# Seven Strassen products for the column pairs of six attention rounds and three merges of a two-block transformer kernel

**Profile.** One profiled execution on the slowest core, in us unless ns is written; L12 is line 12 of the kernel. 1 busy time (PEld: TensorE's weight loads), 2 busy tenths in 40 slices (PEclk: granted clock), 3 DMA queues, 4 the chain that ended last, 5 costly groups with the idle time before them and its releaser, 6 DMA issues.

```text
span 2543.2 us, 28052 instructions
## 1 busy us (share of the span) xinstructions
PE 2520.6 (99%) x11526; PEld 2089.1 (82%) x11526; DVE 1844.6 (73%) x1526; ACT 1302.8 (51%) x1240; POOL 6.2 (0%) x15
## 2 busy tenths in 40 slices
PE   8999999999999999999999999999999999999998
PEld 7888888888888888888888888888888888888886
DVE  5565567888888888866544454555689999999996
ACT  6544555555555555555544453334565555555554
POOL 0000000000000000000000000000000000000000
PEclk9999999999999999999999999999999999999999
DMA  8455446655555555546455555556565555555552
GB/s 281 152 179 182 135 163 202 231 198 200 199 201 198 200 198 200 183 165 215 166 176 172 182 179 186 196 184 198 168 222 195 194 197 199 193 192 195 194 193 93
DMA packets 239615, 480.50 MB, mean 189 GB/s; under 512 B 7632, under 2 KB 7760, under 8 KB 239232
## 3 DMA queue, kind: packets, MB, share of 16 engines
q1 hardware_dynamic: 238496, 474.10, 55.3%
q0 software_dynamic: 992, 4.60, 0.5%
HBM read 476.57 MB, written 2.10 MB: 188 GB/s over the span
## 4 chain that ended last, share of the span: by engine, by line
PE 98%; DVE 1%; ACT 1%; DMA 0%; issue 0%; SPq 0%; DVEq 0%; ACTq 0%
PE acc L609 25%; PE acc L613 25%; PE acc L611 24%; PE misc L613 6%; PE misc L609 6%; PE misc L611 6%; PE misc L642 2%; PE misc L726 0%; PE misc L706 0%; DMA x<-in_x 0%; PE misc L720 0%; PE misc L748 0%; DVE x L1467 0%; PE misc L743 0%; DVE w_lo L1440 0%; ACT w_hi L1013 0%
## 5 line engine op out<-in xcount | busy, mean ns | idle before, releaser
L1440 DVE TENSOR_TENSOR w_lo<-w_raw,w_hi 128x2048 fp32r<-128x2048 f32 x407 | 929.4, 2287 | 330.5 <-ACT w_hi L1013 328.9
L1013 ACT ACTIVATE w_hi<-w_raw 128x2048 fp32r<-128x2048 f32 x407 | 779.2, 1917 | 519.3 <-PE acc L613 395.4
L609 PE MATMUL acc<-w_hi,xt_hi 128*128 128x512 f32 x1456 | 575.9, 396 | 0.4 <-issue 0.4
L613 PE MATMUL acc<-w_hi,xt_lo 128*128 128x512 f32 x1456 | 567.4, 390 | 0.0
L611 PE MATMUL acc<-w_lo,xt_hi 128*128 128x512 f32 x1456 | 566.7, 389 | 0.0
L609 PEld LDWEIGHTS acc<-w_hi,xt_hi 128*128 128x128 f32 x1456 | 273.6, 188 | 58.9 <-issue 2.1
L613 PEld LDWEIGHTS acc<-w_hi,xt_lo 128*128 128x128 f32 x1456 | 273.2, 188 | 57.8
L611 PEld LDWEIGHTS acc<-w_lo,xt_hi 128*128 128x128 f32 x1456 | 273.6, 188 | 55.1
L1440 DVE TENSOR_TENSOR w_lo<-w_raw_more,w_hi 128x2048 fp32r<-128x2048 f32 x101 | 230.9, 2286 | 60.1 <-ACT w_hi L1013 59.7
L1013 ACT ACTIVATE w_hi<-w_raw_more 128x2048 fp32r<-128x2048 f32 x101 | 193.6, 1917 | 155.6 <-PE acc L613 84.6
L609 PE MATMUL misc<-w_hi,xt_hi 128*128 128x512 f32 x640 | 250.2, 391 | 0.0
(11 more groups left out here) (264 smaller groups left out, 3081.2 us busy)
## 6 DMA issues: line engine op xcount, KB each, us to landing
w_raw<-in_w_in SPq DMA_DIRECT2D x136, 1024.0 KB, 5.1
w_raw<-in_w_ffn_up SPq DMA_DIRECT2D x60, 1024.0 KB, 5.1
w_raw<-in_w_up SPq DMA_DIRECT2D x33, 1024.0 KB, 5.2
w_raw<-in_w_out SPq DMA_DIRECT2D x32, 1024.0 KB, 5.1
w_raw<-in_w_down SPq DMA_DIRECT2D x30, 1024.0 KB, 7.3
w_raw_more<-in_w_ffn_up SPq DMA_DIRECT2D x28, 1024.0 KB, 5.0
w_raw<-in_w_ffn_down SPq DMA_DIRECT2D x28, 1024.0 KB, 6.4
w_raw<-in_w_gate SPq DMA_DIRECT2D x27, 1024.0 KB, 5.2
```

The lines of the kernel that those rows point to most:

```text
L609: nc.tensor.matmul(bank, hi[:, j, :], w_hi[:, t % RING, j, :], start=first and j == 0, stop=False, skip_group_check=shared)
L613: end = nc.tensor.matmul(bank, lo[:, j, :], w_hi[:, t % RING, j, :], start=False, stop=last and j == C - 1, skip_group_check=shared)
L1013: nc.scalar.activation(w_hi[:, t % RING], raw_tile(steps[t].slot), ACT.Copy).then_inc(hi_ready, 1)
L1440: nc.vector.tensor_tensor(w_lo[:, t % RING], raw_tile(steps[t].slot), w_hi[:, t % RING].bitcast(F32), ALU.subtract).then_inc(lo_ready, 1)
```

**Starting point.**

| | before |
|---|---|
| median of 3 runs | 2545.1 us (2543.6 to 2545.38) |
| profiled execution, its own time | 2544.77 us |
| its span in the trace | 2543.2 us |
| PE busy | 2520.6 us (99%), 11526 matmuls |
| DVE busy | 1844.6 us (73%) |
| ACT busy | 1302.8 us (51%) |
| DMA | 480.50 MB, mean 189 GB/s |

**Task.**

```python
proj = h @ w_in[l]                                        # first block
qa, ka, va, qb, kb, vb = jnp.split(proj, splits, axis=-1)
...
x = x + jnp.concatenate([ya, yb], axis=-1) @ w_out[l]
x = x + (jax.nn.silu(h @ w_gate[l]) * (h @ w_up[l])) @ w_down[l]
...
proj = h @ w_in[l]                                        # second block
rq, rk, rv, rg, mq, mk, mv, g_ret, g_moba = jnp.split(proj, split_at, axis=-1)
o_ret = jax.nn.silu(rg) * o_ret
merged = jax.nn.sigmoid(g_ret) * (o_ret @ w_ret_up[l]) + jax.nn.sigmoid(g_moba) * (o_moba @ w_moba_up[l])
x = x + merged @ w_out[l]
up = causal_dwconv(h2 @ w_ffn_up[l], conv_w[l], conv_b[l])
a, b = jnp.split(up, 2, axis=-1)
x = x + (jax.nn.silu(a) * b) @ w_ffn_down[l]
```

**Change tried.** In rounds 1, 2, 4, 5, 6 and 7 one pair of column tiles (q and k, in rounds 4 and 5 v and the gate), and in merges 1, 2 and 3 the pair of gates, is computed as in the FFNs: the 8 plain steps of a pair become 11 steps, P1 to P7 of 12 matmuls and four plain ones (G2, G3, U2, U3) of 24. The sums and differences of the activations that the products need are made once more for each block (s_sums, s_lo_piece). The list has 535 steps. Raw tiles keep their 4 slots in the rounds, although B11, B12 and B22 stay in theirs over several steps. The room for the new activation sums comes from the software DMA scratch (16 KB to 1 KB of each partition) and from Y_SLOTS (3 to 2). The steps of the attention's parts are chosen one by one, and the gates of retention and merges go through their silu or sigmoid in a separate pass over SBUF. Round 0 and merge 0 stay plain.

```diff
+ORDER_PAIR = "P1 G2 P5 U2 P3 P6 U3 P7 G3 P2 P4".split()
...
+UNIT_ROUNDS = (1, 2, 4, 5, 6, 7)
+UNIT_MERGES = (1, 2, 3)
...
+def round_order(r):
+    if r not in UNIT_ROUNDS:
+        return tiles_of(*("qkvg" if KIND[r] == "R" else "qkv"))
+    if KIND[r] == "R":
+        return tiles_of("q", "k") + ORDER_PAIR
+    return ORDER_PAIR + tiles_of("v")
+def merge_order(n):
+    gates = ORDER_PAIR if n in UNIT_MERGES else tiles_of("r", "m")
+    return gates + tiles_of("y", "z", n=2) + (tiles_of("D") if n else [])
...
+Unit = namedtuple("Unit", "b_group a_group bank")
+UNITS = {("round", r): Unit(2, 3, 2) if KIND[r] == "R" else Unit(0, 1, 1) for r in UNIT_ROUNDS}
+UNITS.update({("merge", n): Unit(0, 1, 2) for n in UNIT_MERGES})
+UNIT_STEP = {STEP[stage_, name_]: (stage_, name_) for stage_ in UNITS for name_ in ORDER_PAIR}
+SUM_STAGES = [stage_ for stage_, names_ in PROGRAM if "P1" in names_]
...
+def turn_steps(r):
+    if r in UNIT_ROUNDS and KIND[r] != "R":
+        return STEP[("round", r), "v0"], STEP[("round", r), "v2"]
+    return ROUND_T[r] + 6, ROUND_T[r] + 9
+def attention_steps():
+    wide = [ORDER_PAIR.index(name) for name in ("G2", "U2", "P6", "U3", "G3", "P4")] + [11, 12]
+    def early(t0, unit, n):
+        return [t0 + k for k in (wide if unit else range(n))][:n]
+    steps = {0: early(ROUND_T[1], 1 in UNIT_ROUNDS, 7),
+             1: [DOWN_T[0] + k for k in range(4)] + early(ROUND_T[2], 2 in UNIT_ROUNDS, 3),
+             2: early(ROUND_T[3], 3 in UNIT_ROUNDS, 9),
+             3: [ROUND_T[3] + 10 + k for k in range(9)],
+             6: early(ROUND_T[7], 7 in UNIT_ROUNDS, 7),
+             7: early(MERGE_T[0], 0 in UNIT_MERGES, 7)}
+    for r in (4, 5):
+        if r in UNIT_ROUNDS:
+            steps[r] = [STEP[("round", r), name] for name in ("U3", "G3", "P4")]
+            steps[r] += early(ROUND_T[r + 1], r == 5 and 6 in UNIT_ROUNDS, 3)
+        else:
+            steps[r] = [ROUND_T[r] + 12 + k for k in range(4)]
+            steps[r] += early(ROUND_T[r + 1], r == 5 and 6 in UNIT_ROUNDS, 2)
+    return {(r, t): s for r, ts in steps.items() for s, t in enumerate(ts)}
...
 WARM_UP = 14
-Y_SLOTS = 3
+DMA_SCRATCH = 1024
+Y_SLOTS = 2
...
+    def with_products(order, a_weight, a_col, b_weight, b_col, down_weight=None, down_row=0, slots=RING):
         b = len(steps)
         at = {name: b + k for k, name in enumerate(order)}
         where = {"B11": (a_weight, 0, a_col), "B12": (b_weight, 0, b_col),
                  "B21": (a_weight, N, a_col), "B22": (b_weight, N, b_col),
                  "G2": (a_weight, 2 * N, a_col), "G3": (a_weight, 3 * N, a_col),
                  "U2": (b_weight, 2 * N, b_col), "U3": (b_weight, 3 * N, b_col)}
-        where.update({f"D{n}": (up_weight, (i - 1) * N, n * N) for n in range(Q)})
+        where.update({f"D{n}": (down_weight, down_row, n * N) for n in range(Q)})
         release = {"B11": at["P4"], "B12": at["P7"], "B22": max(at["P3"], at["P6"] - 1, at["P7"] - 1),
                    "B21": max(at["P2"], at["P4"] - 1)}
         here = {}
         def need(name):
             if name not in here:
-                here[name] = load(*where[name], release.get(name, at.get(name)), RAW_SLOTS)
+                here[name] = load(*where[name], release.get(name, at.get(name)), slots)
...
+    def block_round(r, weight):
+        cols = [c + r % 2 * N for c in QKV_COL[KIND[r]]]
+        if r not in UNIT_ROUNDS:
+            project(weight, cols)
+        elif KIND[r] == "R":
+            project(weight, cols[:2])
+            with_products(ORDER_PAIR, weight, cols[3], weight, cols[2])
+        else:
+            with_products(ORDER_PAIR, weight, cols[1], weight, cols[0])
+            project(weight, cols[2:])
...
-    base = 16512
...
+    base = DMA_SCRATCH + 128
...
+    stage1_k = place("k_stage1", [P, TOK, N], F32, ph + 16 * KB)
...
+    sa_hi = place("sa_hi", [P, 4, C, P], F32R, ph + 59 * KB)
+    sa_lo = place("sa_lo", [P, 4, C, P], F32R, ph + 67 * KB)
+    sa_sum = place("sa_sum", [P, 4, C, P], F32, ph)
+    a_sum_early = place("a_sum_early", [P, 2 * C, S], F32, ph + 8 * KB)
...
+        def pair_step(t, name, n, forms, s_hi, s_lo, banks, opened, free):
+            def start(*letters):
+                new = [c not in opened for c in letters]
+                for c in letters:
+                    if c not in opened and c in free:
+                        free[c]()
+                opened.update(letters)
+                return new
+            if name in ("G2", "G3", "U2", "U3"):
+                cs = slice(C * int(name[1]), C * int(name[1]) + C)
+                letters = ("beta", "gamma") if name[0] == "G" else ("zeta", "epsilon")
+                late = name[0] == "U" and "U" not in opened
+                def p5_is_copied():
+                    pe.wait_ge(p5_copied, n)
+                products(t, both([banks[c] for c in letters], xt_hi[:, cs], xt_lo[:, cs]), first=start(*letters),
+                         shared=True, between=p5_is_copied if late else None)
+                opened.add(name[0])
+                return
+            letter = {"P1": "alpha", "P6": "alpha", "P7": "alpha", "P5": "epsilon", "P3": "zeta", "P2": "beta",
+                      "P4": "gamma"}[name]
+            new = start(letter)
+            if name == "P6":
+                pe.wait_ge(p1_copied, n)
+            if name == "P7":
+                pe.wait_ge(p6_added, n)
+            if name in S_FORMS:
+                pe.wait_ge(s_lo_done, forms)
+                hi, lo = s_hi[:, S_FORMS[name]], s_lo[:, S_FORMS[name]]
+            else:
+                cs = slice(0, C) if name == "P1" else slice(C, 2 * C)
+                rows = second if name == "P4" else first
+                hi, lo = xt_hi[:, cs, rows], xt_lo[:, cs, rows]
+            products(t, [(banks[letter], hi, lo)], first=new, shared=True)
...
+        def pair_of_columns(stage, after):
+            a_key, b_key = unit_keys(stage)
+            bank = UNITS[stage].bank
+            beta, gamma = pair_banks(pair_of(a_key))
+            zeta, epsilon = pair_banks(pair_of(b_key))
+            banks = {"alpha": misc[:, bank, :], "beta": beta, "gamma": gamma, "zeta": zeta, "epsilon": epsilon}
+            free = {"alpha": lambda: banks_free(("unit", stage)), "beta": lambda: pair_free(a_key),
+                    "zeta": lambda: pair_free(b_key), "epsilon": lambda: pair_free(b_key)}
+            opened = set()
+            for name in ORDER_PAIR:
+                t = STEP[stage, name]
+                pair_step(t, name, nth(stage), s_done(stage), sa_hi, sa_lo, banks, opened, free)
+                after(t)
...
+        def pair_read_by_act(t, name, n, scale, banks, dst_a, dst_b, a_free, b_free):
+            alpha, epsilon = banks
+            if name == "P1":
+                act.wait_ge(tile_used, t + 1)
+                a_free()
+                copy(dst_a[:, 0, :], alpha, scale[:, 0:1]).then_inc(p1_copied, 1)
+            if name == "P5":
+                act.wait_ge(tile_used, t + 1)
+                b_free()
+                copy(dst_b[:, 0, :], epsilon, scale[:, 0:1]).then_inc(p5_copied, 1)
+            if name == "P7":
+                act.wait_ge(tile_used, t + 1)
+                copy(dst_a[:, 1, :], alpha, scale[:, 1:2]).then_inc(p7_copied, 1)
+        def pair_of_columns(t):
+            if t not in UNIT_STEP:
+                return
+            stage, name = UNIT_STEP[t]
+            kind, r = stage
+            scale = rstd[:, 0, :] if kind == "round" and r < 4 else rstd[:, 3, :]
+            alpha, epsilon = misc[:, UNITS[stage].bank, :], acc[:, pair_of(unit_keys(stage)[1]), 1, :]
+            dst_a, dst_b = pair_results(stage)
+            def a_free():
+                if kind == "merge":
+                    act.wait_ge(merged_turned, r)
+                elif KIND[r] == "R":
+                    if r == 4:
+                        act.wait_ge(x_gained, Q)
+                    else:
+                        act.wait_ge(y_normed, r - 2)
+                else:
+                    act.wait_ge(stage_turned, 2 * r)
+                    if KIND[r] == "M":
+                        for h in range(2):
+                            bank_read(act, ("scores", 5, h), h)
+            def b_free():
+                if kind == "merge":
+                    act.wait_ge(merged_ready, r)
+                elif KIND[r] != "R":
+                    act.wait_ge(stage_turned, 2 * r)
+            pair_read_by_act(t, name, nth(stage), scale, (alpha, epsilon), dst_a, dst_b, a_free, b_free)
...
+                            group_read(act, ("round", r, 3))
+                            nc.scalar.activation(ret_g[:], ret_g[:], ACT.Silu).then_inc(ret_gate_done, 1)
...
+        def sigmoid_of_sums(n, j, dst):
+            group_read(act, ("merge", n, j))
+            nc.scalar.activation(dst[:], dst[:], ACT.Sigmoid).then_inc(sigmoid_done, 1)
...
+        def pair_read_by_dve(t, name, n, scale, banks, dst_a, dst_b, read):
```

(175 more changed lines are left out.)

407 lines of the change are left out of this document (193 added, 214 removed).

**Forecast.** The prediction took TensorE to bound the kernel nearly everywhere. From 2545.1 us it took off 23.6 us for matmuls saved and added 7 us for losses in the pairs, giving 2528.5 us, range 2521 to 2541 us.

**Outcome.** The edit hardly moved the run time (+0.49%).

The kernel after takes 2557.18 us (median of 5 runs, 2556.18 to 2557.76) where the kernel before takes 2544.96 us: ratio 1.0049, 95% interval 1.0034 to 1.0064. It is 12.2 us slower, where a gain of 16.6 us was forecast, and outside the range. The execution profiled took 2557.65 us, with a span of 2556.0 us.

The account below looks back on a forecast made before the run.

Parts of the forecast that it names:

- what bounds the kernel, and the saving: TensorE, busy 2520.6 of 2543.2 us; 12 fewer matmuls of 0.2187 us save 2.62 us a pair, 23.6 us over nine pairs.
- 0 to 2 us lost in each pair, 7 us in all: In the nine pairs: estimated loss from VectorE's added work and late raw-tile loads, taken off the 23.6 us saved.
- most in rounds 1, 2, 6 and 7: Where most of the estimated 7 us of losses was expected to fall.
- a balance over a whole round: Rounds, tightest case: VectorE's work with rope and softmax, about 57 of 60 to 62 us, near the limit.
- the tiles made ahead: Around a round's pair: three tiles made ahead, with the plain v steps behind, let VectorE catch up; no separate size.
- the FFNs as evidence: The FFNs run the same eleven steps with TensorE busy 739.55 of 740 us, though with six raw slots.
- the four raw slots: In the pairs: four raw slots against the FFNs' six make some loads late; part of the 7 us lost.
- The sum: Whole kernel: 2545.1 us less 23.6 saved plus 7 lost gives 2528.5 us.
- The strongest other way: Six rounds: VectorE and late raw tiles set the pace, 4 to 5 us more per pair, near 2553 us; slower 0.08.

**Why the prediction was wrong.**

**The main cause.** The kernel became 12.2 us slower, since in five of the nine pairs TensorE waits for results that VectorE and ScalarE make late, mostly small ones of the attention and of the pair itself, in round 4 weight splits too, and since it ran at half its clock for a while after five of these waits. That is 24.0 us of new idle time and about 12 us of slower matmuls (20.5 us at half the clock, up to 10.2 us of it lost) against 23.6 us saved. The main source of the lateness is VectorE's work: without the 36 raw sums (2.28 us each) the kernel took 2539.0 us, 18.2 us less. Without the activation sums ahead of round 4's pair it took 2550.34, with no late loads 2550.85, with the softmax part ahead of the split 2551.61, and with all four at once 2520.12 us. The single gains (18.2, 6.8, 6.3 and 5.6 us) come to 36.9 us, and all together gave 37.1. That the sums agree is chance, as they do not in single stages: in round 1 the single edits gave 2.1, nothing and 3.1 us (the activation sums lie elsewhere), all together 8.7; in merge 1 leaving out the raw sums alone gave 3.8 and the late loads alone 4.6, and both together could give no more than 4.6.

**Right: what bounds the kernel, and the saving.** The saving of 12 matmuls of 0.2187 us, 2.62 us a pair, was forecast; where nothing stalls, it was measured as 2.73 us (round 5) and 2.5 us (merges 2 and 3), and as 2.7 us in each pair with all four causes taken away. Free of stalls, the whole kernel came to 2520.12 us, where the count says 2545.0 - 23.6 = 2521.4.

**Wrong: "0 to 2 us lost in each pair, 7 us in all", "most in rounds 1, 2, 6 and 7".** This is the step that failed. Against 23.6 us saved, 35.8 us were lost (23.6 + 12.2). Stage by stage, against the kernel with all four causes taken away, in which nothing stalls, it is 8.7 us in round 1, 5.8 in round 2, 10.2 in round 4, 7.2 in round 7, 4.6 in merge 1 and 0.7 in round 6 (together 37.2 us, near the 37.1 us by which the two kernels' times differ). The most is lost in round 4, which was not named, and hardly anything in round 6, which was. The estimate had come from a balance over a whole round (57 us of VectorE's work in 60 to 62 us), and from the tiles made ahead, which were to let VectorE catch up. VectorE's side of the balance was right by size (58.96 us measured in round 1). TensorE's side was too short: it left out the small matmuls of the attention, and round 1 takes 73.3 us even where nothing stalls. So there was more slack over the round than the balance said, and five times the loss all the same: the balance isn't what decides. TensorE doesn't wait for the sum of VectorE's work, it waits for given results with a date: the copy of P5 ahead of the second half of U2, the read of P6 ahead of P7, the probabilities ahead of their transposes. Tiles made ahead do not help there, as those results cannot be made ahead. The round with the highest share of VectorE's time (84%, round 6) stalled 0.5 us, and one with 70% (round 7) 4.7.

**Wrong: the FFNs as evidence.** The prediction took it from the FFNs that the eleven steps run with TensorE busy 739.55 of 740 us. There no softmax and no rope stands in the queues between the steps. The FFN's own activation sums stand in its plain steps ahead of the first pair (435 to 440 us of the kernel before), between splits alone, and cost TensorE nothing. In round 2 the copy of P5, 0.7 us long, came 3.9 us late: behind the split of P6 on ScalarE, behind the attention part of the step before, which waited for VectorE's 1/sum, which stood behind a raw sum and a split. Each engine works its queue in order in all these chains. By the Trainium skill, Perfetto Trace Analysis, "Tensor Engine Instruction (MATMUL, LD_WEIGHTS)", VectorE and ScalarE are strict first-in first-out, while TensorE can pull a weight load ahead of matmuls; the chains here agree.

**Not seen: the activation sums of the second block.** The prediction gave them no term. They are 5.1 us of VectorE's time at the end of round 4's k steps and 2.3 us soon after (`a_sum_early`, `sa_sum`, `sa_lo`), between two ropes, the scaling of x and the first raw sum. From 1172 to 1198 us VectorE was busy 25.83 of 26 us and TensorE 19.13. Without these sums round 4 took 96.2 us in place of 103.3. Where round 4 was left plain and the sums stayed, it still lost 2.8 us.

**Half right: the four raw slots.** That some loads come late was forecast, and it takes part in merge 1: the load of G3 starts when U3's split frees a slot, takes 5.06 us, and the read of P6 stands behind G3's split. With U3 and G3 taken from a tile that is there, merge 1 went from 90.7 to 86.1 us. With the late loads kept and the raw sums left out it went to 86.9 us, so the stall needs both. Rounds 1 and 2 did not move by the loads, and the whole gave 6.3 us.

**Not seen: the clock.** The sum took 0.2187 us for every matmul. After five of the places where TensorE stood, it got half its clock for 3.4 or 6.8 us, and 11 matmuls took 4 us where 21 did so just after. Each 3.4 us of it costs up to 1.7 us, but not always: round 1 took 82.0 us with 6.8 us at half the clock, and 82.1 us with none where U3 and G3 came from a tile that is there, as TensorE then stood 3.2 us longer for later probabilities. The Trainium skill, TensorE: Matmul & The Clock Gate, "What's actually happening", has a gate that passes 4 or 8 of 8 pulses by how busy TensorE has recently been, 1.2 or 2.4 GHz; the trace agrees, as it shows levels of 0.5 and 1.0 alone.

**The strongest other way.** It was said to be VectorE and the late tiles setting the pace in six rounds, 4 to 5 us lost in each pair, 2553 us. Its direction and nearly its size came true (4.0 us lost per pair on average, 35.8 / 9), but not its picture: it is 4.6 to 10.2 us in five pairs, 0.7 in one and next to nothing in three. Its chance of 8% was far too low for what the rows then at hand showed: a new load of 38.0 us against 39.4 us in a pair, with softmax on top.

**What stays open.** How the loss of rounds 1 and 7 divides between the amount of VectorE's work and the place of the softmax parts was not settled: each edit alone left 3 us or more of idle time, and only together did they take it all. Nor was the length of the raw sums told apart from ScalarE's wait for them. Shorter softmax parts by themselves were not tried, nor which of the four edits could be spared.

**What to carry to other kernels.**

When a change saves time on the busiest engine by adding work to a second one, do not balance the second over the stage: list each result for which the first has to wait, with its date, and count in the second engine's queue all that stands ahead of it, other engines' hand-overs included. Take the change where the queues are empty and leave it out elsewhere: four of the nine pairs gave 7.3 us (2537.22 against 2544.49), all nine cost 12.2. And expect stalls of TensorE of two to four microseconds to cost more than their length, by an amount that cannot be told ahead: here 24.0 us of new idle time came with up to 10.2 us lost at the lower clock, with the softmax part ahead of the split 22.7 us came with 3.4, and without the raw sums 13.0 us with 1.7.

**What the runs showed of the hardware that was not expected.**

- Idle gaps of 2.0 us (round 7, at 1442.64 us) and 2.7 us (merge 1) were each followed by a stretch of 3.4 us at half the clock, which began 1.6 and 0.8 us after TensorE had started again; a gap of 2.0 us at 1424.09 us was followed by none. In merge 1 the matmuls behind the gap show it, 14 records in 4.9 us:

```profile
1572.40:1575.10 2.70, 0.03 (x1) 0.00 (x0) 2.70 (x3) 1.91 (x1) 0.00 (x0) 1.00 0.88 324
1575.10:1580.00 4.90, 4.90 (x14) 3.88 (x15) 4.90 (x3) 2.16 (x2) 0.00 (x0) 0.65 0.63 214
```

- Between first and last matmul the stretches came in two lengths only, 3.4 and 6.8 us, and which stall got one differed between kernels that were equal up to there: behind round 2's stall of 3.9 us it was 3.4 us in the kernel after and 6.8 us in the one without the second block's activation sums, and behind round 1's stall of 2.9 us ahead of P7 it was 6.8 us in the first and nothing in the second.
- So the runs of one kernel differ too. Without the raw sums the ten runs went from 2536.89 us at a mean granted clock of 0.998 to 2542.0 us at 0.995, and the longer a run, the lower its clock. With all four causes taken away, where TensorE has the full clock between first and last matmul, the four runs lay within 1.2 us.
